# First transfers in pieces, value products in column tiles, eight raw buffers, tables loaded sooner, product rows first on DVE

## The diff under test

The raw ring has 8 buffers in place of 7; the room comes from sharing tiles (gate, hidden and the squares in one, u_rows and p_rows in qp). The first transfer of memory tokens and the first weight unit are each cut, and the pieces are queued alternately; ScalarE and VectorE round the memory tokens in three pieces. The squares of the memory tokens are taken as soon as each half is there, and summed by two additions in place of two reductions. The value products become column tiles of 32 rows that give rows by channels; VectorE normalizes them as it takes them from PSUM, and a new step turn_o transposes them. ScalarE loads the table of Silu after a norm and that of Ln after the last gate of every feed-forward block. For the first units of a feed-forward block, the places of the splits are moved behind the steps that end the first groups.

```diff
-N_RAW, N_HI, N_LO = 7, 4, 3
+N_RAW, N_HI, N_LO = 8, 4, 3
...
         yield "turn_p", l, 0
+        yield "turn_p", l, 1
         yield from fill[2]
-        yield "turn_p", l, 1
+        yield "o", l, 0
         yield from fill[3]
-        yield "o", l, 0
+        yield "turn_o", l, 0
         yield "o", l, 1
-        yield from proj_steps(b + 2, 0, 0)
+        part = proj_steps(b + 2, 0, 0)
+        yield part[0]
+        yield "turn_o", l, 1
+        yield part[1]
...
+for f in range(2 * DEPTH):
+
+    u, second_gate, third = UNIT_OF["out", f, 0, 0], PLAN.index(("in", f, 1, 1)), PLAN.index(("in", f, 2, 0))
+    HI_BEFORE[u + 1] = third
+    if f:
+        HI_BEFORE[u], LO_BEFORE[u - 1], LO_BEFORE[u] = second_gate, second_gate, third
...
-                if i < 2:
-                    cols = slice(i * (N_PAR + D), N_PAR + (i + 1) * D)
-                    sp.dma_start(first[:, cols], d["first"][:, cols]).then_inc(mem_loaded[i], 16)
+                if i == 0:
+                    for piece in range(2):
+                        cols = slice(piece * (N_PAR + 512), N_PAR + (piece + 1) * 512)
+                        sp.dma_start(first[:, cols], d["first"][:, cols]).then_inc(mem_loaded[piece], 16)
+                        cols = slice(piece * D, (piece + 1) * D)
+                        sp.dma_start(raw[:, 0, cols], d["weights"][0][:, cols]).then_inc(first_full[piece], 16)
+                    continue
+                if i == 1:
+                    cols = slice(N_PAR + D, N_PAR + 2 * D)
+                    sp.dma_start(first[:, cols], d["first"][:, cols]).then_inc(mem_loaded[2], 16)
...
-                pool.wait_ge(turned, turn_value("turn_q", l, 0))
                 pool.wait_ge(keys_sent, 16 * l + 16)
                 pool.dma_start(rows_in[:, :, :], d["cache_v"][l].rearrange("(i p) e -> p i e", p=P)).then_inc(values_loaded, 16)
...
+                    if half and v % 4 in (0, 3):
+
+                        act.activation(preload[:, :], eps[:, :], ACT.Silu)
...
-                    if f == 2 * DEPTH - 1 and j == NJ - 1:
+                    if j == NJ - 1:
 
                         act.activation(preload[:, :], eps[:, :], ACT.Ln)
...
-                        dve.tensor_reduce(square_sums[:, half, :], mem_square[:, 4 * half:4 * half + 4, :].rearrange("p k m -> p m k"),
-                                          axis=AX.X, op=ALU.add).then_inc(squares_summed, 1)
...
+                own(dve.tensor_tensor(square_sums[:, 4:8, :], mem_square[:, 0:4, :], mem_square[:, 4:8, :], ALU.add))
+                dve.tensor_tensor(square_sums[:, 0:2, :], square_sums[:, 4:6, :], square_sums[:, 6:8, :], ALU.add).then_inc(squares_summed, 1)
...
+                elif kind == "o":
+
+                    l, half = step[1:]
+                    g = GROUP_OF["o", l, half]
+                    dve.wait_ge(group_done, g + 1)
+                    for c in range(2):
+                        e = 2 * half + c
+                        last = dve.tensor_scalar(qp[0:R, e * HD:(e + 1) * HD], group_bank(g)[0:R, c * HD:(c + 1) * HD],
+                                                 p_inv[0:R, e:e + 1], None, ALU.mult)
+                    last.then_inc(group_read, 1)
...
-                    for c in range(4):
-                        k = 4 * half + c
-                        for rows, held in ((slice(0, DEC0), values), (slice(DEC0, R), rows_in)):
-                            for m in range(MT):
-                                last = pe.matmul(turn_bank(t)[:, c * RC + rows.start:c * RC + rows.stop], held[:, m, k * P:(k + 1) * P],
-                                                 p_t[:, 4 * half + 2 * (c // 2) + m, rows], start=m == 0, stop=m == MT - 1)
-                    last.then_inc(turned, 1)
+                    for e in range(2):
+                        cols = slice((2 * half + e) * HD, (2 * half + e + 1) * HD)
+                        for m in range(MT):
+                            for at in range(0, R, TILE):
+                                rows, held = slice(at, min(at + TILE, R)), values if at < DEC0 else rows_in
+                                last = pe.matmul(group_bank(g)[rows, e * HD:(e + 1) * HD], p_t[:, 4 * half + 2 * e + m, rows],
+                                                 held[:, m, cols], start=m == 0, stop=m == MT - 1)
+                    last.then_inc(group_done, 1)
```

More of the change, by code:

```diff
@@ L127, in plan @@
     yield from kv_steps(0, 0)
-    yield "mem_square",
+    yield "mem_ss",
     yield "kv", 0, 0, 1, 0
-    yield "mem_ss",
     yield "kv", 0, 0, 1, 1
@@ L197 @@
 UNIT_OF = {s: i for i, s in enumerate(UNITS)}
-GROUPS_512 = [s[:3] for s in PLAN if s[0] in ("in", "z", "q") and s[3] == 0 or s[0] == "score"]
+GROUPS_512 = [s[:3] for s in PLAN if s[0] in ("in", "z", "q") and s[3] == 0 or s[0] in ("score", "o")]
 GROUP_OF = {s: i for i, s in enumerate(GROUPS_512)}
-IN_TURN = ("mem_ss", "turn_x", "turn_h", "turn_k", "turn_b", "turn_q", "turn_p", "pool", "pool_w", "conv", "o")
+IN_TURN = ("mem_ss", "turn_x", "turn_h", "turn_k", "turn_b", "turn_q", "turn_p", "pool", "pool_w", "conv", "turn_o")
 TURNS = [s for s in PLAN if s[0] in IN_TURN]
@@ L206, in ends_on_act @@
 def ends_on_act(step):
-    return step[0] in ("mem_ss", "turn_k", "q") or step[0] == "z" and step[2] != 1
+    return step[0] in ("mem_ss", "turn_k", "q", "score") or step[0] == "z" and step[2] != 1
 def ended_of(steps):
@@ L279, in program @@
         cache_t = sb("cache_t", [P, KC, NMEM])
[L280 to L287, removed]
+        gated = sb("gated", [P, D])
+        gate, hidden = (gated[:, i * 2 * HB:(i + 1) * 2 * HB].rearrange("p (j c) -> p j c", j=2) for i in range(2))
+        c_rows, b_rows = gated[:, 0:DC], gated[:, DC:2 * DC]
+        square = gated
+        q_t = gated[:, 0:KC * R].rearrange("p (c t) -> p c t", t=R)
         qp = sb("qp", [P, D])
-        q_t = conv[:, 0:2, :, :].rearrange("p i c t -> p (i c) t")
+        u_rows, p_rows = qp[:, 0:DC], qp[:, DC:2 * DC]
+        conv_y = sb("conv_y", [P, 4, R])
         p_t = sb("p_t", [P, 2 * NH, R])
@@ L296, in program @@
         mats = sb("mats", [P, N_MAT])
-        square = qp
-        mem_square, square_sums = cache_t, keys_t[:, 0:2, :]
+        mem_square, square_sums = cache_t, keys_t
         ones = sb("ones", [P, 1])
@@ L333, in gain, with mem_ks, mem_chunks @@
             return (PAR_FFN + l * 16, PAR_MIX + l * 8, PAR_ATT + l * 8, PAR_FFN + l * 16 + 8)[k]
+        def mem_ks(piece):
+            return (slice(0, 2), slice(2, 4), slice(4, 8))[piece]
+        def mem_chunks(piece):
+            ks = mem_ks(piece)
+            return mem_t[:, ks.start * NMEM:ks.stop * NMEM].rearrange("p (k m) -> p k m", m=NMEM)
         def mem_gain(i):
@@ L343, in sem @@
             return ctx.enter_context(nc.semaphore(name))
+        first_full = [sem(f"first_full{half}") for half in range(2)]
         raw_full = [sem(f"raw_full{i}") for i in range(N_RAW)]
@@ L347, in program @@
         x_loaded, ident_loaded, mats_loaded = sem("x_loaded"), sem("ident_loaded"), sem("mats_loaded")
-        mem_loaded, keys_loaded, values_loaded = [sem(f"mem_loaded{half}") for half in range(2)], sem("keys_loaded"), sem("values_loaded")
+        mem_loaded, keys_loaded, values_loaded = [sem(f"mem_loaded{piece}") for piece in range(3)], sem("keys_loaded"), sem("values_loaded")
         pool_w_loaded, p_state_loaded, u_state_loaded = sem("pool_w_loaded"), sem("p_state_loaded"), sem("u_state_loaded")
@@ L435, in _ @@
                 if l:
-                    pool.wait_ge(turned, turn_value("pool_w", l - 1))
+                    pool.wait_ge(turned, turn_value("turn_o", l - 1, 1))
                     load_states(l)
@@ L464, in _ @@
                 pool.dma_start(d["mem_v"][l], values[0:OUT_ROWS, 0, :]).then_inc(values_sent, 16)
-                pool.wait_ge(turned, turn_value("o", l, 1))
+                pool.wait_ge(group_done, group_value("o", l, 1))
             pool.dma_start(final_gain[0:R, :], d["final_norm"].partition_broadcast(R)).then_inc(gain_loaded, 16)
@@ L477, in split @@
             def split(i):
-                act.wait_ge(raw_full[i % N_RAW], 16 * (i // N_RAW + 1))
+                if i:
+                    act.wait_ge(raw_full[i % N_RAW], 16 * (i // N_RAW + (i % N_RAW > 0)))
                 if i >= N_HI:
@@ L486, in split @@
                         cols = slice(c * 512, (c + 1) * 512)
+                        if i == 0 and c % 2 == 0:
+                            round_mem(c // 2)
+                            act.wait_ge(first_full[c // 2], 16)
                         last = act.activation(w_hi[:, i % N_HI, cols], raw[:, i % N_RAW, cols], ACT.Copy,
@@ L493, in split, with round_mem, square_mem @@
                 last.then_inc(split_hi, 1)
[L495 to L499, removed]
+            def round_mem(piece):
+                act.wait_ge(mem_loaded[piece], 16)
+                act.activation(m_hi[:, mem_ks(piece), :], mem_chunks(piece), ACT.Copy).then_inc(mem_hi, 1)
+            def square_mem(half):
```

(70 more changed lines are left out.)

2 lines of the change are left out of this document (1 added, 1 removed).

## What the kernel has to compute

```python
def layer(x, l, conv_prefix, pool_prefix, pos0, mk, mv):
    x = x + 0.5 * swiglu_ffn(rms_norm(x, ffn_norm[l, 0]), ffn_w_in[l, 0], ffn_w_out[l, 0])
    mix, conv_state, pool_state = token_mix(rms_norm(x, mix_norm[l]), conv_prefix, pool_prefix, pos0,
                                            mix_w_in[l], conv_w[l], pool_w[l], pool_scale[l], mix_w_out[l])
    x = x + mix
    x = x + cross_attend(rms_norm(x, xattn_norm[l]), mk, mv, xattn_wq[l], xattn_wo[l])
    x = x + 0.5 * swiglu_ffn(rms_norm(x, ffn_norm[l, 1]), ffn_w_in[l, 1], ffn_w_out[l, 1])
    return x, conv_state, pool_state

def swiglu_ffn(h, w_in, w_out):
    g, u = jnp.split(h @ w_in, 2, axis=-1)
    return (jax.nn.silu(g) * u) @ w_out

def cross_attend(h, k, v, wq, wo):
    q = (h @ wq).reshape(bsz, L, N_XHEADS, XHEAD_DIM)
    s = jnp.einsum('blhd,bmhd->bhlm', q, k).astype(jnp.float32) * (XHEAD_DIM ** -0.5)
    pr = jax.nn.softmax(s, axis=-1)
    o = jnp.einsum('bhlm,bmhd->blhd', pr, v).reshape(bsz, L, D_MODEL)
    return o @ wo
```

## Baseline

| what | before |
|---|---|
| time, median of 3 runs | 669.7 us (654.81 to 739.57) |
| the profiled execution: its time, its span | 654.59 us, 653.0 us |
| TensorE busy | 620.7 us (95%) |
| VectorE busy | 520.4 us (80%) |
| ScalarE busy | 472.6 us (72%) |
| weight transfers | 188 of 1024.0 KB, 199.23 MB |
| HBM read over the span | 314 GB/s |

### One profiled run, no edit

One profiled execution on the slowest core, in us unless ns is written; L12 is line 12 of the kernel. 1 busy time (PEld: TensorE's weight loads), 2 busy tenths in 40 slices (PEclk: granted clock), 3 DMA queues, 4 the chain that ended last, 5 costly groups with the idle time before them and its releaser, 6 DMA issues.

```text
span 653.0 us, 10069 instructions; the slowest of 8 cores (647.7 to 653.0 us)
## 1 busy us (share of the span) xinstructions
PE 620.7 (95%) x2976; PEld 505.2 (77%) x2976; DVE 520.4 (80%) x473; ACT 472.6 (72%) x518; POOL 14.5 (2%) x36
## 2 busy tenths in 40 slices
PE   2898999999999999999999899999999999999996
PEld 2676888878787787888888688888778788788884
DVE  3559887887989568978788778887898947898885
ACT  4579786778869359767667977778787836877774
POOL 0000010000100000000000000000010000000000
PEclk9799999999999999999999899999999999999999
DMA  8999999999999969999999999999999996999980
GB/s 242 327 299 278 329 340 332 342 341 333 337 341 337 339 219 319 302 339 338 344 339 338 333 338 341 346 339 328 338 341 332 339 327 213 310 328 344 343 297 29
DMA packets 29699, 206.01 MB, mean 315 GB/s; under 512 B 3578, under 2 KB 3706, under 8 KB 5328
## 3 DMA queue, kind: packets, MB, share of 16 engines
q1 hardware_dynamic: 27888, 199.23, 91.3%
q0 software_dynamic: 1760, 6.14, 2.9%
HBM read 204.24 MB, written 1.12 MB: 314 GB/s over the span
## 4 chain that ended last, share of the span: by engine, by line
PE 79%; ACT 6%; DVE 6%; DMA 4%; issue 4%; SPq 0%; ACTq 0%; DVEq 0%
PE psum L829 24%; PE psum L832 24%; PE psum L840 23%; DMA raw<-in_weights 4%; PE psum L848 3%; ACT w_hi L492 2%; DVE w_lo L676 2%; PE psum L1009 2%; ACT w_hi L487 1%; DVE w_lo L671 1%; ACT L554 1%; PE psum L996 1%; DVE keys_t L712 1%; DVE u_rows L745 0%; DVE conv L779 0%
## 5 line engine op out<-in xcount | busy, mean ns | idle before, releaser
L671 DVE TENSOR_TENSOR w_lo<-raw,w_hi 128x2048 fp32r<-128x2048 f32 x172 | 389.4, 2284 | 16.8 <-ACT w_hi L492 9.9
L492 ACT ACTIVATE w_hi<-raw 128x2048 fp32r<-128x2048 f32 x172 | 325.6, 1915 | 25.7 <-DMA raw<-in_weights 14.4
L829 PE MATMUL psum<-w_hi,x_hi 128*128 128x512 f32 x448 | 180.8, 404 | 1.0 <-ACT gate L590 1.0
L832 PE MATMUL psum<-w_hi,x_lo 128*128 128x512 f32 x448 | 175.7, 392 | 0.0
L840 PE MATMUL psum<-w_lo,x_hi 128*128 128x512 f32 x448 | 120.4, 390 | 0.7 <-DVE w_lo L671 0.7
L829 PEld LDWEIGHTS psum<-w_hi,x_hi 128*128 128x128 f32 x448 | 84.6, 189 | 20.7 <-issue 4.3
L840 PEld LDWEIGHTS psum<-w_lo,x_hi 128*128 128x128 f32 x448 | 84.0, 188 | 19.3 <-issue 1.5
L832 PEld LDWEIGHTS psum<-w_hi,x_lo 128*128 128x128 f32 x448 | 84.9, 189 | 15.9
L829 PE MATMUL psum<-w_hi,y_hi 128*128 128x512 f32 x240 | 94.4, 394 | 1.5 <-DVE y_lo L676 1.5
L832 PE MATMUL psum<-w_hi,y_lo 128*128 128x512 f32 x240 | 93.5, 389 | 0.0
L840 PE MATMUL psum<-w_lo,y_hi 128*128 128x512 f32 x240 | 74.0, 389 | 0.0
(11 more groups left out here) (103 smaller groups left out, 402.4 us busy)
## 6 DMA issues: line engine op xcount, KB each, us to landing
raw<-in_weights SPq DMA_DIRECT2D x188, 1024.0 KB, 12.1
cache_t<-in_cache_k_t POOLq DMA_DIRECT2D x2, 1024.0 KB, 11.5
first<-in_cache_v POOLq DMA_DIRECT2D x2, 1024.0 KB, 14.8
first<-in_first SPq DMA_DIRECT2D x1, 568.0 KB, 6.1
first<-in_first SPq DMA_DIRECT2D x1, 512.0 KB, 10.3
pool_w<-in_pool_w POOLq DMA_DIRECT2D x2, 256.0 KB, 6.4
x<-in_x SPq DMA_DIRECT2D x1, 448.0 KB, 17.4
cache_t<-in_final_norm POOLq DMA_DIRECT2D x1, 448.0 KB, 3.7
```

The source lines that it names most:

```text
L492: last = act.activation(w_hi[:, i % N_HI, :], raw[:, i % N_RAW, :], ACT.Copy)
L671: last = dve.tensor_tensor(w_lo[:, i % N_LO, :], raw[:, i % N_RAW, :], w_hi[:, i % N_HI, :].bitcast(f32), ALU.subtract)
L829: pe.matmul(out, a_hi, hi[:, cols], start=first, stop=False)
L832: inst = pe.matmul(out, a_lo, hi[:, cols], start=False, stop=False)
```

## Forecast, written ahead of the run

TensorE and the weight transfers were taken to bound the kernel closely together, TensorE setting the end. Gains of 5 + 4 + 3.5 + 1 = 13.5 us take the profiled 654.6 us to 641 us; range 632 to 655.

## Timing with the edit

New time over old: 0.9874, so faster.

The changed kernel takes 646.4 us (median of 4 runs, 645.68 to 646.9); the kernel before takes 654.34 and 654.81 us in the runs that are compared with it. The ratio is 0.9874, with a 95% interval of 0.9851 to 0.9898: about 8 us or 1.3% less, where 13.5 us had been forecast.

What follows compares the result with a forecast made beforehand.

Steps and rivals of the forecast that it cites:

- The start: Before TensorE's first weights: an 11.8 us wait becomes about 8, sums of squares leave the path; 6 us gained, 5 counted.
- First attention: First layer's attention: the eighth buffer takes one more unit ahead during the transfers' standstill, 3.1 us, plus a shorter stall; 4 us.
- Second attention and end: Where TensorE limits: value products with transposes 5.6 us for 7.05, 1.5 saved; wait for product rows 2 us; together 3.5 us.
- Other block beginnings: Beginnings of the blocks not counted in the other terms: 1 us gained in all.
- Work taken from TensorE in such a stretch is worth little: From 258 to 356 us, TensorE busy and transfer share 1.00: saving TensorE work gains little; no size given.
- The way to the other side: Product rows ahead of splits return raw buffers later; transfers lose about 1.5 us at each of eight blocks; near 660 us.

## Looking back

### Why the prediction was wrong

The kernel took 646.4 us and not 641: inside the stated range of 632 to 655, but the gain was 8.2 us and not 13.5, and 1.3% is short of the 2% that the prediction held most likely. **The main cause of the outcome is that the weight transfers swallowed what TensorE won at the start, and that the gain came instead from shorter waits of TensorE where the later blocks begin and from cheaper value products in attention:** on the mean of the cores, mixing blocks gave 1.9 us, feed-forward blocks after the first 3.2 us, attention 1.7 us, together 6.9 of 8.3 before rounding, while of the 4.5 us that TensorE was ahead early in the first feed-forward block (6.7 us between the slowest cores) only 1.4 were left at its end. Even these 1.4 us go with the clock: three cores had a granted clock of 1.00 from the start before the change, and their block ended at 143.5 to 144.2 us, against 143.4 to 145.2 us after it. That the transfers held the block back is shown by halving the bytes of each weight unit: with the engines' program unchanged, TensorE was then busy 15.00 of 15 us near the end of that block in place of 12.84, and the block ended about 2 us sooner.

- **The start, 5 us forecast, 1.4 measured; the step that failed is "of the 6 us that TensorE gains I let 5 through".** TensorE gained 4.5 us, and by another sum: the first weights came 1.1 us sooner on the mean (11.0 to 9.9 us; 11.8 to 10.1 on the slowest cores) and not 3.8; the rest was the wait of 2.5 us for the sums of squares, which went as forecast, and the clock. And the transfers did not let it through: they ran at 279 GB/s in the first 30 us against 282 before, on the slowest core of each kernel, and from 48 to 141 us their share was 1.00 on every core, at 337 to 340 GB/s, and at 345 on one core from 126 to 141 us. The page HBM Reference of the Trainium skill (section Specifications (TRN2)) gives about 358 GB/s for each core when both cores of a memory domain stream; the trace's 345 lies just under it.
- **First attention, 4 us forecast by one more weight unit ahead, 1.4 measured.** The mechanism was wrong: the attention block isn't set by transfers. It took 46.2 us with eight buffers, with seven, and with half the bytes. Its gain is the value products, 2 x 1.86 us in place of 7.05, less two rows of transposes of 0.55 us and a wait of 0.6 us for the rest (the rows less their rounded part) of the second half.
- **The eighth buffer** does count, though not where I put it: with seven, the median core was some 3 to 4 us later at the end, compared in part across chips, and mixing and attention were unchanged. At full clock it showed in the last feed-forward block, on one core of two (93.8 us in place of 92.1). In which of the other feed-forward blocks it acts stays open.
- **Second attention and end, 3.5 us forecast, 1.1 measured.** The value products were priced about right, 3.9 us forecast and 3.7 measured in place of 7.05. The transposes are eight instructions a layer and not sixteen, two rows of 0.55 us. But TensorE's waits in this block rose from 0.7 to 2.4 us, where the first layer's rose to 1.4: the most of the difference is a new wait of 0.7 us ahead of the second half of the value products, for a copy of the values that the trace shows ending just before it. So 0.4 us was left. The last feed-forward block gained 0.7 of the 2 us that I gave it.
- **Other block beginnings, 1 us forecast, 4.4 measured** (3.7 on cores at full clock). This is the term that I sized too small. I priced the wait for the product rows (gate times up) alone, and left out the second table: loading Ln after the last gate shortened the mixing blocks, which went back from 50.5 to between 51.3 and 51.7 us with that load alone undone. Loading Silu's table late again cost up to 3 us in three feed-forward blocks, and the old order of the splits up to 2.1; the two overlap, as both together gave 2.4.
- **"Work taken from TensorE in such a stretch is worth little"**, said of 258 to 356 us with a transfer share of 1.00, doesn't hold for that stretch's block: half the bytes didn't shorten feed-forward 2 of layer 1 (103.2 to 103.3 us both ways), while TensorE's shorter waits where it begins, 1.3 to 0.4 us, did, by 0.7 us. A share of 1.00 there means that a transfer is always under way into a free buffer, not that someone waits for it.
- **The way to the other side**, splits so late that the transfers lose 1.5 us in each of eight blocks, didn't come: with the old order of the splits put back, three feed-forward blocks took 0.6 to 0.8 us longer and the first ended as before.

The 8.2 us are not all the kernel's own. Before the change some cores had a lowered clock in the beginning (0.89 to 0.92 in the first 30 us) and again where feed-forward 1 of layer 2 begins (0.93), and after it none had: 2.3 of the 8.3 us of mean gain go with that. The two cores that kept full clock throughout had spans of 647.7 and 648.4 us before, and the eight cores after have 641.1 to 644.1. That the clock fell on some cores and not on others at the same waits is luck in the size of the gain, and the prediction had no term for it. No run undid the pieces of the start or the column tiles of the value products alone, so their shares are read from the traces of before and after.

### What to carry to other kernels

A transfer queue that is busy all the time isn't yet a bound: halve the bytes and see which blocks move. Here one block at a share of 1.00 kept its 103.3 us with half the bytes, and another ended about 2 us sooner. An early gain is worth only what the next saturated resource lets through, so price it at the end of that stretch and not where it arises. A table load or a long split in front of a short operation that others wait for costs time at each block's beginning: here 0.9 to 1.2 us for a load of 1.28 us, and 0.6 to 0.8 us for the place of the splits. So load the table where the old function was used last, and place the short operation first. And compare cores at the same clock, or a part of the gain is the clock's.

### What the runs showed of the hardware

The same wait met two clocks. Before the change, feed-forward 1 of layer 2 begins with a wait of TensorE of 2.2 us for product rows on every core, and cores 5 and 7 are nearly equal in TensorE's busy time in the stretch around it (length, busy time of each engine, granted clock, DMA share, GB/s):

```profile
core 7: us, PE busy (x) PEld busy (x) DVE busy (x) ACT busy (x) POOL busy (x), PEclk, DMA share, GB/s
350.00:375.00 25.00, 22.82 (x99) 18.22 (x98) 19.64 (x20) 20.76 (x26) 0.53 (x1) 0.93 1.00 332
...
core 5: us, PE busy (x) PEld busy (x) DVE busy (x) ACT busy (x) POOL busy (x), PEclk, DMA share, GB/s
350.00:375.00 25.00, 22.83 (x106) 18.37 (x105) 21.03 (x17) 20.97 (x25) 0.53 (x1) 1.00 1.00 334
```

Core 7 was granted 0.93 and took 104.6 us for the block, core 5 had 1.00 and took 103.2. Four cores went the one way and four the other, so the fall of the clock after the same pause cost 1.4 us beyond the pause's own length, on half of the cores. After the change TensorE waits 0.3 to 1.3 us in that block, and all eight cores have 1.00 from 350 to 375 us.

A table load took 1.28 us. The page ScalarE: Activation LUTs of the Trainium skill (section What ACT_TABLE_LOAD costs) gives about 1283 ns for it, and the trace agrees. The page adds a drain of about 1380 ns to every switch, and for that the trace shows no room: before the change, where feed-forward 2 of layer 1 begins on core 7, the split ahead of the load ended at 254.71 us (250.99 + 3.72), the load began at 254.72 and ended at 256.00, and the gate began at 256.02. So what came off the path at each block was the load and a split in front of the gate.
